# Compressing a paged cache with three products for two neighbouring blocks in place of four, on one Trainium2 core

**Profile.** The page is one execution under the profiler, slowest core; times in us unless marked ns, Lnnn a source line. Parts: engine busy times, 40 slices in busy tenths (PEclk is TensorE's granted clock), DMA queues, the critical chain, the costliest instruction groups (busy, mean ns, idle before and its releaser), DMA issues. The chain is left out here.

```text
span 2933.1 us, 33357 instructions
## 1 busy us (share of the span) xinstructions
PE 2438.4 (83%) x12788; PEld 1602.2 (55%) x12788; DVE 1172.3 (40%) x2239; ACT 836.0 (29%) x1758; POOL 189.5 (6%) x256
## 2 busy tenths in 40 slices
PE   5999999999996888992987399778869998939772
PEld 4788788888885676452432146644436665424220
DVE  5544444444441696222111400157745555321114
ACT  2343343343341232220100200126525554111002
POOL 0000000000000000002000100000031121020001
PEclk9999999999998878995989699769979999969996
DMA  5502202202203164107999470200057774539994
GB/s 192 162 8 119 117 8 118 117 8 118 118 4 100 36 102 174 41 15 283 404 426 426 176 262 17 74 1 1 1 230 262 260 253 145 210 119 405 425 427 179
DMA packets 112205, 479.79 MB, mean 164 GB/s; under 512 B 42097, under 2 KB 50289, under 8 KB 81201
## 3 DMA queue, kind: packets, MB, share of 16 engines
q1 hardware_dynamic: 74896, 299.58, 27.4%
q0 software_dynamic: 21696, 160.45, 14.4%
q10 hardware_dynamic: 15488, 18.07, 1.8%
HBM read 435.13 MB, written 47.00 MB: 164 GB/s over the span
## 5 line engine op out<-in xcount | busy, mean ns | idle before, releaser
L1763 DVE TENSOR_TENSOR cc_lo<-cc_bank,cc_hi 64x512 fp32r<-64x512 f32 x512 | 352.8, 689 | 483.1 <-ACT cc_hi L1718 478.9
L1718 ACT CAST cc_hi<-cc_bank 64x512 fp32r<-64x512 f32 x512 | 297.6, 581 | 522.1 <-PE cc_bank L1628 518.6
L1672 PE MATMUL cc_bank<-cc_hi,cc_w_hi 128*128 128x512 f32 x1024 | 431.3, 421 | 5.9 <-DVE cc_w_lo L1846 5.9
L1672 PE MATMUL cc_bank<-cc_hi,cc_w_lo 128*128 128x512 f32 x1024 | 407.1, 398 | 0.0
L1672 PE MATMUL cc_bank<-cc_lo,cc_w_hi 128*128 128x512 f32 x1024 | 406.6, 397 | 0.0
L1230 PE MATMUL moe_bank<-all_arena 128*64 128x512 f32 x1024 | 252.6, 650 | 66.2 <-DMA all_arena<-in_moe_w_gate_up 63.2
L1672 PEld LDWEIGHTS cc_bank<-cc_hi,cc_w_hi 128*128 128x128 f32 x1024 | 194.4, 190 | 46.0 <-DVE cc_w_lo L1846 6.3
L1672 PEld LDWEIGHTS cc_bank<-cc_hi,cc_w_lo 128*128 128x128 f32 x1024 | 193.5, 189 | 47.0
L1672 PEld LDWEIGHTS cc_bank<-cc_lo,cc_w_hi 128*128 128x128 f32 x1024 | 194.9, 190 | 33.6
L1230 PEld LDWEIGHTS moe_bank<-all_arena 128*64 128x64 f32 x1024 | 82.7, 150 | 233.2 <-issue 152.3
L1628 PE MATMUL cc_bank<-all_ident,cc_raw 128*128 128x128 f32 x1024 | 156.9, 277 | 31.2 <-DMA cc_raw<-in_cache_cmp_kv,cc_idx 27.3
(11 more groups left out here) (431 smaller groups left out, 3293.2 us busy)
## 6 DMA issues: line engine op xcount, KB each, us to landing
all_arena<-in_moe_w_gate_up SPq DMA_DIRECT2D x64, 2048.0 KB, 36.5
all_arena<-in_moe_w_down SPq DMA_DIRECT2D x64, 1024.0 KB, 39.3
y_rows<-all_arena ACTq DMA_DIRECT2D x32, 512.0 KB, 8.9
all_arena<-in_cache_win_kv SPq DMA_DIRECT2D x8, 1024.0 KB, 5.4
out_s_win<-in_cache_win_kv SPq DMA_DIRECT2D x8, 1008.0 KB
all_arena<-in_kv_w SPq DMA_DIRECT2D x3, 2048.0 KB, 14.5
y_rows<-cc_zero SPq DMA_DIRECT2D x1, 4352.0 KB, 26.6
all_arena<-in_b_w_qg SPq DMA_DIRECT2D x1, 4288.0 KB, 24.6
```

The lines of the kernel that those rows point to most:

```text
L1672: ins = pe.matmul(BM[n][:, :], w[:, kv, t, cols], x[:, r, heads, sub], start=(sp_ == 0 and sh == 0 and i == 0), stop=(sp_ == 7 and sh == 1 ...
L1718: ins = nc.scalar.copy(place_of(hi, g2, st), turned_rows(g2, st))
L1763: ins = v.tensor_tensor(place_of(lo, g2, st), turned_rows(g2, st), place_of(hi, g2, st), ALU.subtract)
```

**Starting point.**

| | us |
|---|---|
| median of 3 runs (lowest, highest) | 2937.09 (2936.46, 2938.57) |
| the profiled execution, its own time | 2934.82 |
| its span, first to last instruction | 2933.1 |
| PE busy in the span | 2438.4 (83%) |
| DVE busy | 1172.3 (40%) |
| ACT busy | 836.0 (29%) |
| POOL busy | 189.5 (6%) |
| granted TensorE clock, mean | 0.903 |

**Computes.**

```python
sub = rows.reshape(bsz, n_sub, 16, 2, N_KV, HEAD_DIM)          # n_sub = 256
w1 = cmp_w1.reshape(2, 2, 16, HEAD_DIM, CMP_HIDDEN)            # K/V, first/second half
lo = einsum('bnskgd,ksdh->bnkgh', sub, w1[:, 0])
hi = einsum('bnskgd,ksdh->bnkgh', sub, w1[:, 1])
hid = gelu(lo[:, :-1] + hi[:, 1:] + pe_bias[:, None, :])       # 255 blocks, 256 wide
ckv = einsum('bnkgh,khd->bnkgd', hid, cmp_w2)
```

**Patch.** For two neighbouring blocks, with e = x[2n], o = x[2n+1] and f = x[2n+2], the change forms (W0+W1) o, W1 (f-o) and W0 (e-o). Block 2n is the first plus the third, block 2n+1 the first plus the second. Each product is 512 columns wide (4 heads by 128 pairs), with its own sum in PSUM for each half of the hidden columns: 6 banks, 18 matmuls a step.

ACT now copies each turned bank to `rows` with even and odd rows apart (a read of PSUM with a step of two numbers, `move_rows`); there are two `rows` tiles. DVE forms both differences (`differ`); ACT rounds the odd rows (`odd_hi`) and the differences (`diff_hi`), DVE makes the remainders (`diff_lo` and the end of `differ`). At the end of a unit ACT copies the first product's two banks to the even places of `hid` (`move_mid`), DVE adds the others (`add`, four times), and ACT applies gelu in place in step 0 of the next unit. The output and the bias product now use the two banks of the turns.

The order becomes all 8 K units, then all 8 V units, with the split weights of one kind in place at a time: they are made in quarters, in the first unit for K, and in unit 7 and the start of unit 8 for V. So every sample is gathered twice. The bias sum is made in two parts in steps 4 and 5 of units 0 and 1. The zeros for the spare rows are now read from `hid[0]`, and ACT waits for that store before it first writes there. SP starts loading V's weights when the bias sum of K is done (`w_used`).

```diff
+        w_hi, w_lo, w_sum = s.sb("w_hi", [P, 3, 8, CMP_H], F32R), s.sb("w_lo", [P, 3, 8, CMP_H], F32R), s.sb("w_sum", [P, 2, CMP_H])
+        pe_sum = w_sum[:, 0]
-        hi, lo = s.sb("hi", [P, NR, NKV, 258], F32R), s.sb("lo", [P, NR, NKV, 258], F32R)
-        hid = [s.sb(f"hid{i}", [P, 2, 2, 256]) for i in range(2)]
+        AHEAD = NR - 1
+        hi, lo = s.sb("hi", [P, NR, 3, NKV, P], F32R), s.sb("lo", [P, NR, 3, NKV, P], F32R)
+        rows = [s.sb(f"rows{i}", [P, 4, NKV, P]) for i in range(2)]
+        hid = [s.sb(f"hid{m}", [P, NKV, 256]) for m in range(2)]
-        ck, cv = s.sb("ck", [P, 2, 256]), s.sb("cv", [P, 2, 256])
+        made = s.sb("made", [P, 2, 256])
-        BT, BM, BO = bank[0:2], bank[3:7], bank[7]
+        BT, BM = bank[0:2], bank[2:8]
...
+        def jobs_of(sp_, first, bias, last):
+            kinds = []
+            if not (last and sp_ + AHEAD >= 8):
+                kinds.append(("turn", 0))
+            if sp_ in (1, 2) and not first:
+                kinds.append(("out", sp_ - 1))
+            if sp_ == 6 and bias:
+                kinds.append(("bias", 0))
+            if not (last and sp_ + AHEAD >= 8):
+                kinds.append(("turn", 1))
+            return kinds
...
+        def for_units(eng, unit):
+            unit(0, 0, 0, first=True, bias=True)
+            unit(1, 0, 1, bias=True)
+            with eng.Fori(2, DEC_B - 1) as b:
+                unit(b, 0, b)
+            unit(DEC_B - 1, 0, DEC_B - 1, swap=True)
+            unit(DEC_B, 1, 0, fresh=True)
+            unit(DEC_B + 1, 1, 1)
+            with eng.Fori(2, DEC_B - 1) as b:
+                unit(b + DEC_B, 1, b)
+            unit(NU - 1, 1, DEC_B - 1, last=True)
...
+                    gather(b, b)
+                with pool.Fori(0, DEC_B) as b:
+                    gather(b + DEC_B, b)
...
-                sp.wait_ge(w_split, 1)
-                sp.wait_ge(pe_summed, 1)
-                sp.dma_start(w1[:, :, :], A["cmp_w1"].rearrange("k (t p) h -> p k t h", p=P)[:, 1]).then_inc(w_in[1], 16)
+                sp.wait_ge(w_used, 1)
+                sp.dma_start(w1[:, :, :], w1_rows[:, 1]).then_inc(w_in[1], 16)
                 sp.wait_ge(spare_zeroed, 1)
                 sp.wait_ge(raw_in[3], 16)
-                sp.dma_start(spare_rows.rearrange("(b r) n -> r b n", r=RB), bc(zero[:, :].unsqueeze(1), [RB, NMORE, D])).then_inc(spare_out, 16)
+                sp.dma_start(spare_rows.rearrange("(b r) n -> r b n", r=RB), bc(hid[0][0:RB, :, :].rearrange("p a n -> p (a n)").unsqueeze(1), [RB, NMORE, D])).then_inc(spare_out, 16)
...
+                        r, at = sp_ % NR, 0
+                        for n, (var, m) in enumerate(itertools.product(range(3), range(2))):
+                            if m == 0 and var < 2:
+                                pe.wait_ge(x_ready, 16 * u + 2 * sp_ + 1 + var)
                             if sp_ == 0 and not first:
-                                pe.wait_ge(hid_ready, 4 * unit + n - 3)
-                            for sh in range(2):
-                                t = sp_ + 8 * sh
-                                cols = slice(P * m, P * m + P)
-                                heads, sub = slice(2 * gp, 2 * gp + 2), slice(sh, sh + 256)
-                                for i, (w, x) in enumerate(((w1_hi, hi), (w1_hi, lo), (w1_lo, hi))):
-                                    ins = pe.matmul(BM[n][:, :], w[:, kv, t, cols], x[:, r, heads, sub],
-                                                    start=(sp_ == 0 and sh == 0 and i == 0), stop=(sp_ == 7 and sh == 1 and i == 2))
+                                if var == 0:
+                                    pe.wait_ge(mid_moved, 2 * u - 1 + m)
+                                else:
+                                    pe.wait_ge(summed, 4 * u - 5 + 2 * var + m)
+                            for i, (w, x) in enumerate(((w_hi, hi), (w_hi, lo), (w_lo, hi))):
+                                ins = pe.matmul(BM[n][:, :], w[:, var, sp_, P * m:P * m + P], x[:, r, var, :, :],
+                                                start=(sp_ == 0 and i == 0), stop=(sp_ == 7 and i == 2))
                             if sp_ == 7:
...
+                def move_rows(b2, t, k, e):
+                    act.wait_ge(turned, t + 1)
+                    if not (isinstance(t, int) and t < 4):
+                        act.wait_ge(x_ready, t - 2 - e)
                     for g2 in range(2):
-                        ins = nc.scalar.copy(place_of(hi, g2, st), turned_rows(g2, st))
-                    ins.then_inc(hi_moved, 1)
-                def unit(u, kv, first=False, last=False, bias=False):
-                    steps = next_steps(u, kv, last)
+                        src = BT[b2][64 * g2:64 * g2 + 64, :].rearrange("p (q n two) -> p two q n", q=2, two=2)
+                        dst = rows[k % 2][64 * e:64 * e + 64].rearrange("p v (q g) n -> p v q g n", g=2)[:, 0:2, :, g2, :]
+                        ins = nc.scalar.copy(dst, src)
+                    ins.then_inc(rows_moved, 1)
+                def odd_hi(n, k):
+                    act.wait_ge(rows_moved, 2 * n + 2)
+                    nc.scalar.copy(hi[:, k % NR, 0], rows[k % 2][:, 1]).then_inc(hi_moved, 1)
+                def diff_hi(n, k):
+                    act.wait_ge(diff_made, n + 1)
+                    nc.scalar.copy(hi[:, k % NR, 1:3], rows[k % 2][:, 2:4]).then_inc(hi_moved, 1)
+                def move_mid(u):
+                    if isinstance(u, int) and u == 0:
+                        act.wait_ge(spare_out, 16)
+                    else:
+                        act.wait_ge(out_done, 2 * u)
+                    for m in range(2):
+                        act.wait_ge(mm_done, 6 * u + 1 + m)
+                        nc.scalar.copy(hid[m][:, :, 0:256:2], BM[m][:, :].rearrange("p (g n) -> p g n", g=NKV)).then_inc(mid_moved, 1)
+                def weights_hi(kv, quarter):
+                    ts = slice(2 * quarter, 2 * quarter + 2)
+                    if quarter == 0:
+                        act.wait_ge(w_in[kv], 16)
+                    if kv == 1:
+                        act.wait_ge(step_done, quarter + 1) if quarter < 3 else act.wait_ge(mm_done, 6 * DEC_B)
+                    for var, half in ((2, 0), (1, 8)):
+                        nc.scalar.copy(w_hi[:, var, ts], w1[:, half + 2 * quarter:half + 2 * quarter + 2]).then_inc(w_hi_made, 1)
+                    act.wait_ge(w_sum_made, 4 * kv + quarter + 1)
+                    nc.scalar.copy(w_hi[:, 0, ts], w_sum[:, :, :]).then_inc(w_hi_made, 1)
+                def activate(u, kv, gp, m):
+                    act.wait_ge(summed, 4 * u + 3 + m)
+                    if isinstance(u, int) and u < 2 and gp == 0 and m == 0 and kv == 0:
+                        act.wait_ge(pb_moved, u + 1)
+                    part = hid[m][:, 2 * gp:2 * gp + 2, :]
+                    nc.scalar.activation(part, part, ACT.Gelu_apprx_tanh, bias=pe_bias[:, 2 * kv + m:2 * kv + m + 1]).then_inc(hid_ready, 1)
...
+                        if nxt is not None:
+                            move_rows(places[0], turn_at(u, sp_, 0), nxt, 0)
+                        if split is not None:
+                            diff_hi(8 * u + split, split)
+                        if sp_ == 7:
+                            move_mid(u)
+                        if nxt is not None:
+                            move_rows(places[1], turn_at(u, sp_, 1), nxt, 1)
+                            odd_hi(8 * u + nxt, nxt)
+                        if sp_ == 0 and not first:
+                            for gp in range(2):
+                                for m in range(2):
+                                    activate(u - 1, 0 if fresh else kv, gp, m)
+                        if first and sp_ in (0, 1, 3):
+                            weights_hi(0, (1, 2, None, 3)[sp_])
+                        if swap and sp_ in (2, 4, 6):
+                            weights_hi(1, sp_ // 2 - 1)
+                        if fresh and sp_ == 0:
+                            weights_hi(1, 3)
...
+                def differ(n, k):
+                    r = rows[k % 2]
+                    v.wait_ge(rows_moved, 2 * n + 2)
+                    v.tensor_tensor(r[:, 2, :, 0:127], r[:, 0, :, 1:128], r[:, 1, :, 0:127], ALU.subtract)
+                    v.tensor_tensor(r[:, 3], r[:, 0], r[:, 1], ALU.subtract).then_inc(diff_made, 1)
+                    v.wait_ge(hi_moved, 2 * n + 1)
+                    v.tensor_tensor(lo[:, k % NR, 0], r[:, 1], hi[:, k % NR, 0], ALU.subtract).then_inc(x_ready, 1)
+                def diff_lo(n, k):
+                    v.wait_ge(hi_moved, 2 * n + 2)
+                    v.tensor_tensor(lo[:, k % NR, 1:3], rows[k % 2][:, 2:4], hi[:, k % NR, 1:3], ALU.subtract).then_inc(x_ready, 1)
...
+                def add(u, half, m):
+                    n = 2 if half == 1 else 4
+                    v.wait_ge(mid_moved, 2 * u + 1 + m)
+                    v.wait_ge(mm_done, 6 * u + n + 1 + m)
```

(47 more changed lines are left out.)

325 lines of the change are left out of this document (146 added, 179 removed).

**Forecast.** The prediction took PE's product matmuls to bound the kernel. Its terms, from products -178 to seam +26, sum to -116: 2937.1 - 116 = 2821, rounded to 2820 us (chance 0.62), range 2785 to 2905.

**After the run.** New time over old: 0.9543, so faster.

The changed kernel takes 2804.56 us (median of 4 runs, 2802.13 to 2809.14), the kernel before 2937.5 beside it: ratio 0.9543, 95% interval 0.9531 to 0.9555. That is 133 us less, where 117 were forecast. The profiled execution has a span of 2800.4 us, at a mean granted clock of 0.896 (0.903 before).

A forecast was written before the change was run, and what follows sets the result against it.

The forecast's parts named there:

- Rivals 1 and 2: Slower strided PSUM reads: moves of 1.0 us, about 2890, chance 0.15; or 1.13 to 1.26, 2957 to 3018, chance 0.12.
- Rival 3: The clock falls at each seam between units, 15 x 2.3 = 35 us: 2855 us, chance 0.06.
- rival 4: The seam between units is covered and the quarters cost little: 2785 to 2795 us, chance 0.05.
- Products, -178: 6 of 24 matmuls a step go on PE: 768 x 0.232 us, all on the path, -178 us.
- Product start -1, old V wait -5.9 and its clock -2.3: First product about 1 us earlier; PE's 5.9 us wait for V's split weights and 2.3 us of lower clock go.
- Seam, +26: Between units PE waits for gelus and a move behind DVE's additions: 1.7 us on average, 15 seams, +26 us.
- First unit, +12: Weight quarters and bias chain delay unit 0, so unit 1 could start at 91 instead of 79: +12 us.
- Zeros, +18 and clock +2.3: ACT waits for the zeros' store before writing `hid[0]`, unit 1 starts at 109: +18 us, plus 2.3 for the clock.
- Unit 1, +3: Unit 1's bias chain on DVE: +3 us.
- Swap, +8: V's weight quarters in units 7 and 8 make ACT and DVE alternate: bounds 0 and 11, taken as +8 us.
- Tail, +2: After the last product two additions stand before the gelus: +2 us.
- Gathers, 0: Twice as many gathers, issued 23 us before need and landing in 13.9 us: hidden, at no cost.

The follow-up runs named there:

- e6: Changed kernel with its four moves out of PSUM a step reading plain, with step 4, step 8 and step 2: 2806.2 us, ratio 0.9549.
- e5: Changed kernel without the matmul with the low part of the weights in every product, 768 fewer in all: 2741.4 us, ratio 0.9329.
- e9: The changed kernel once more, unedited: 2811.4 us, ratio 0.9562.
- e2: Changed kernel with DVE's differences in step 7 placed between the first pair of additions and the second: 2800.0 us, ratio 0.9526.
- e12: e8 with the zeros read from `made` and 15 of 16 bias sum terms left out in units 0 and 1: 2771.7 us, ratio 0.9429.
- e1: Changed kernel with the zero rows' store issued before the wait for the bias sum: 2793.6 us, ratio 0.9505.
- e7: Changed kernel with V's weight quarters in steps 3, 5 and 6 of unit 7 instead of 2, 4 and 6: 2808.6 us, ratio 0.9558.
- e8: Changed kernel with the three edits of e1, e2 and e7 together: 2778.6 us, ratio 0.9455.
- e3: Changed kernel with V's indirect gathers replaced by small plain loads: 2812.6 us, ratio 0.9569.
- e4: Changed kernel with 15 of the 16 terms of the bias sum left out in both units that make one: 2808.3 us, ratio 0.9555.
- e10: e8 with 15 of the 16 terms of the bias sum left out in units 0 and 1: 2777.7 us, ratio 0.9457.

**Why the prediction held, step by step.**

- **Which case.** The likeliest one came: products saved, seam stalled, most of the rest near its price. 2820 was 15 us too high. Rivals 1 and 2 fall with L1769 at 582 ns, and e6 shows that it isn't the step of two alone. The Trainium skill ("Advanced Engine Details and Errata", section PSUM Cachelines) asks for pairs of neighbouring fp32 values for best throughput; for ACT's copies out of PSUM the runs don't agree: 580 plain, 580 to 584 scattered. Rival 3 falls at the plain seams of this kernel, but it is real in e5, and in unit 1 waits of 0.6 and 1.3 us brought the clock down in e9. Rival 4 was half right: the seam is partly covered.
- **Products, -178.** Right: 3 x 768 matmuls, nine starts from 204.63 to 206.47, 0.230 each. A steady step is 5.03 us (5.06 forecast), which is 4 us over 16 units.
- **Product start -1, old V wait -5.9 and its clock -2.3.** Right: first product at 35.6 for 37.2; no wait for V's split weights is left.
- **Seam, +26.** The mis-sized term. K unit: 43.96 - (8 x 5.03 + 2 x 1.24) = 1.24 us. V unit: 44.6 - (8 x 5.03 + 2 x 1.78) = 0.8 us. Mean 1.0, not 1.7: 15 seams, +15. The chain of steps was the right one (e2 removes 0.8 of it by the order alone); it was laid out with durations, where instructions that follow one another on an engine start 0.60 (for 0.68) and 0.62 (for 0.71) us apart. That this is all of the 0.7 us was not tried. The prediction had that as a reason for rival 4 and left it out of the sum.
- **First unit, +12.** Right in size: unit 1 could have started at 91.5, forecast 91. Its parts were less right. Steps 1 to 6 start at 41.8, 46.9, 53.2, 60.9, 65.9 and 72.6, 0.8 to 2.2 us before their forecast, and step 6 lasts 13.7 us for 12: behind the wait of 3.2 us for the bias sum the clock fell, and from 80.23 to 85.57 PE did nine matmuls and a turn, 5.3 us for what takes 2.5 at the full level (a wait of 0.3 is in it), so 2.6 us were lost. The forecast had no clock term here, so its 91 owes something to luck. The chain's part is 7.3 us (e12); that the rest is the quarters' is by difference, no run took them out.
- **Zeros, +18 and clock +2.3.** Unit 1 at 107.4, forecast 109; the wait is 15.8 us and the clock behind it 2.6, together 18.4, not 20.3. e1 takes both away and gains 17.8 (18.8 against e9).
- **Unit 1, +3.** 46.9 - 43.96 = 3.0 in this profile, and 4.5 in e9, where the clock fell. e12 shows 2.3 for the chain's part.
- **Swap, +8.** Too small: (54.3 - 43.96) + (48.4 - 44.6) = 14.1. The value was taken near the first unit's, against a bound of 11 that left out what shares the steps: the output's copy behind the quarter on DVE (3.2 us, e7 moves it), a moved row (3.9) and the middle copy (3.5), and the clock, which falls to its lower level behind each of the three waits. Behind the first PE did one turn and six matmuls in 3.43 us (399.76 to 403.19) for 1.82 at the full level: 1.6 lost, so about 5 for the three (an estimate).
- **Tail, +2.** 11.8 us from the start of the last product to the next stage, 9.0 before: +2.8. In e8 the same tail takes 10.0 at full clock, so 1.8 of it is the clock's.
- **Gathers, 0.** Right (e3). Only in e8, with the store beside the first half-gathers, did PE wait once for rows, 0.8 us.

With the measured values the sum is -178 - 4 - 1.6 - 8.2 + 15 + 13.4 + 15.8 + 2.6 + 3.0 + 14.1 + 2.8 = -125.1, where the 13.4 is 91.5 less an undisturbed 35.6 + 8 x 5.03 + 2.3. The stage fell by 130.2. The last 5.1 us are not assigned. The two large errors, -11 at the seam and +6 at the swap, were of opposite sign; that 2820 came as near as it did owes something to that.

**What to carry to other kernels.**

When an engine's work is cut, list what it used to hide with times of need and not with totals: here a store, a bias chain and the splitting of two sets of weights, all free or cheap before, make 49 of the 180 us come back (13.4 + 15.8 + 2.6 + 3.0 + 14.1). A tile that is lent to a DMA as a source is a lock on its next writer; issue such a transfer first, and borrow the tile that is wanted last. When a wait is removed and the gain fails to come, look at the moment at which the transfer behind it lands: the same shortening of the chain let unit 1 start 3.6, 1.0 and 7.3 us earlier (e4, e10, e12), as the store allowed. Price a wait of PE with the clock that it may cost, and read an odd unit from more than one profile: the same waits came with the fall and without it.
